# Second block: output weights of two column tiles in one panel, and filler pieces from step 6 on

**Trace summary.** The page is one execution under the profiler, slowest core; times in us unless marked ns, Lnnn a source line. Parts: engine busy times, 40 slices in busy tenths (PEclk is TensorE's granted clock), DMA queues, the critical chain, the costliest instruction groups (busy, mean ns, idle before and its releaser), DMA issues. The chain is left out here.

```text
span 3987.8 us, 46397 instructions
## 1 busy us (share of the span) xinstructions
PE 3732.7 (94%) x16604; PEld 2834.0 (71%) x16604; DVE 1839.9 (46%) x2070; ACT 1097.6 (28%) x1740; POOL 1351.6 (34%) x736
## 2 busy tenths in 40 slices
PE   6999999999997999999999995999899979999998
PEld 4666788887885666788887884777665658766666
DVE  6565123223154555213223154872666459446655
ACT  2334101112111333201112212123465221335542
POOL 1222344333342222334442342443322345333224
PEclk9999999999998999999999997999999989999999
DMA  4000111111123000111111123111111231111122
GB/s 138 27 27 27 46 54 45 49 43 32 38 77 102 27 27 27 49 52 45 48 45 38 35 66 111 46 43 32 36 29 30 80 105 48 32 36 34 33 69 85
DMA packets 68105, 200.75 MB, mean 50 GB/s; under 512 B 7888, under 2 KB 13264, under 8 KB 67408
## 3 DMA queue, kind: packets, MB, share of 16 engines
q1 hardware_dynamic: 55696, 153.94, 13.2%
q10 hardware_dynamic: 12224, 44.31, 3.0%
HBM read 177.24 MB, written 20.97 MB: 50 GB/s over the span
## 5 line engine op out<-in xcount | busy, mean ns | idle before, releaser
L479 POOL TENSOR_TENSOR Whi<-stage,b_credit 128x1024 fp32r<-128x1024 f32 (+2 forms) x364 | 575.2, 1580 | 2550.2 <-PE psA L436 1365.8
L436 PE MATMUL psA<-Hhi,Whi 128*128 128x512 f32 x2560 | 806.1, 396 | 33.3 <-DVE Hlo L2028 32.6
L436 PE MATMUL psA<-Hlo,Whi 128*128 128x512 f32 x2560 | 791.6, 391 | 0.0
L436 PE MATMUL psA<-Hhi,Wlo 128*128 128x512 f32 x2560 | 791.1, 390 | 0.0
L482 POOL TENSOR_TENSOR Wlo<-stage,Whi 128x1024 fp32r<-128x1024 f32 (+2 forms) x364 | 776.0, 2132 | 28.5
L436 PEld LDWEIGHTS psA<-Hhi,Whi 128*128 128x128 f32 x2560 | 480.1, 189 | 154.2 <-ACT Hhi L1927 36.5
L436 PEld LDWEIGHTS psA<-Hlo,Whi 128*128 128x128 f32 x2560 | 482.7, 189 | 101.5
L436 PEld LDWEIGHTS psA<-Hhi,Wlo 128*128 128x128 f32 x2560 | 482.5, 188 | 101.1
L417 PE MATMUL psT<-Hhi,Whi 128*128 128x512 f32 x1024 | 432.4, 422 | 75.9 <-DVE Hlo L1292 41.3
L417 PE MATMUL psT<-Hhi,Wlo 128*128 128x512 f32 x1024 | 410.0, 400 | 0.0
L417 PE MATMUL psT<-Hlo,Whi 128*128 128x512 f32 x1024 | 409.8, 400 | 0.0
(11 more groups left out here) (280 smaller groups left out, 4676.6 us busy)
## 6 DMA issues: line engine op xcount, KB each, us to landing
stage<-in_w SPq DMA_DIRECT2D x200, 512.0 KB, 3.5
stage<-in_w SPq DMA_DIRECT2D x100, 256.0 KB, 2.6
xs<-X ACTq DMA_DIRECT2D x4, 4096.0 KB, 13.9
stage<-in_w SPq DMA_DIRECT2D x32, 384.0 KB, 3.1
b_wk<-xs ACTq DMA_DIRECT2D x22, 512.0 KB, 3.3
b_wk<-in_x SPq DMA_DIRECT2D x8, 512.0 KB, 3.5
rope<-in_ropes ACTq DMA_DIRECT2D x4, 1024.0 KB, 10.0
stage<-in_w SPq DMA_DIRECT2D x32, 128.0 KB, 2.0
```

The costliest lines, as they stand in the source:

```text
L436: mm = pe.matmul(dst[h], w[:, cols], r[k][:, h * HALF:(h + 1) * HALF], start=first and k == order[0] and r is rhi and w is whi, stop=last ...
L479: pool.tensor_tensor(Whi[:, b, 0:n], stage[:, b, 0:n], s.credit[:, 0:1].broadcast_to([P, n]), ALU.add).then_inc(s.w_hi, 1)
```

**Timings so far.**

- time, median of 3 runs: 3995.48 us (3990.06 to 3997.67)
- the profiled execution, its own time: 3989.65 us
- its span in the profile: 3987.8 us
- busy: TensorE / VectorE / ScalarE / GpSimd: 94% / 46% / 28% / 34%
- last pair, step 8 to the last values, second layer: about 3841.4 to 3913.6 us
- output stage, second layer: about 3913.6 to 3971.6 us
- granted TensorE clock, mean: 0.976 of full speed

**Reference program.**

```python
def _layer(x, ...):
    h = _rms_norm(x, norm_g)
    (a, a_glu, z_conv, c_q, c_kv, k_rope, z_mla, u_sg, v_sg, z_sg) = jnp.split(h @ w_in, idx, axis=-1)
    y_conv = _conv_branch(a, a_glu, ...) * jax.nn.silu(z_conv)             # 256 features
    y_mla = _mla_branch(c_q, c_kv, k_rope, ...) * jax.nn.silu(z_mla)       # 8 heads, 512 features
    y_sg = _sgu_branch(u_sg, v_sg, ...) * jax.nn.silu(z_sg)                # 256 features
    y = jnp.concatenate([_rms_norm(y_conv, g_conv), _rms_norm(y_mla, g_mla), _rms_norm(y_sg, g_sg)], axis=-1)
    return x + y @ w_out                                                   # w_out is 1024 x 1024
```

**Modification.** It does three things, all in the second block. The "p" panels hold four row tiles of two neighbouring column tiles, 1024 columns in the place of 512, and there are 8 of them in the place of 16. The 16 "o" pieces stand at other places of the last pair: (6, 1) is the place behind the turns of step 6, (7, 0) the one ahead of those of step 7. Before there were two in each step from 8 to 15. The copies, splits and reloads that the "o" pieces need are moved to match.

```diff
-O_STEPS = {(8 + n // 2, n % 2): (O_ORDER[n // 2], n % 2) for n in range(2 * KT)}
+O_AT = ((6, 1), (7, 0), (7, 1), (8, 1), (9, 0), (9, 1), (10, 1), (11, 0), (11, 1), (12, 1), (13, 0), (13, 1), (14, 0),
+        (14, 1), (15, 0), (15, 1))
+O_STEPS = {at: (O_ORDER[n // 2], n % 2) for n, at in enumerate(O_AT)}
...
-    out += [(("p", j, half), 4, P) for half in (0, 1) for j in range(KT)]
+    out += [(("p", jj, half), KT, P) for half in (0, 1) for jj in range(KT // 2)]
...
-                    w = PAN2[("p", j, half)]
+                    w, part = PAN2[("p", j // 2, half)], slice(j % 2 * HALF, (j % 2 + 1) * HALF)
                     pe.wait_ge(s.w_split, L * NP + w + 3)
                     if n >= 4:
                         pe.wait_ge(*x_ready.upto(L + 1, n - 3))
-                    three_pass_half(pe, out_bank(n), env.Whi[:, w % 2], env.Wlo[:, w % 2],
+                    three_pass_half(pe, out_bank(n), env.Whi[:, w % 2, part], env.Wlo[:, w % 2, part],
                                     [Hhi[:, 2 + k] for k in range(4)], [Hlo[:, 2 + k] for k in range(4)], 4, P, half,
-                                    s.panel_begun, None if j else y_split).then_inc(out_filled.sem, 1)
+                                    None if j % 2 else s.panel_begun, None if j else y_split)\
+                        .then_inc(out_filled.sem, 1)
...
             def fill(L, i):      # ScalarE, last pair
-                if i in (2, 3, 4, 5):
-                    j = O_TILES[i - 2]
-                    act.activation(Hhi[:, j], X[:, j], ACT.Copy).then_inc(y_hi.sem, 1)
-                elif i == 6:
+                if i in (2, 4):
+                    for j in O_TILES[i - 2:i]:
+                        act.activation(Hhi[:, j], X[:, j], ACT.Copy).then_inc(y_hi.sem, 1)
+                elif i == 5:
                     act.wait_ge(*k_done.upto(L, 2 * M_HEADS))
...
-                elif i == 8:
+                elif i == 6:
                     act.wait_ge(*y_lo.upto(L, 4))
                     for j in O_TILES:
                         act.dma_start(X[:, j], xs_v[:, j]).then_inc(x_back[1].sem, 16)
...
             def fill(L, i):      # VectorE, last pair
-                if i in (3, 4, 5, 6):
-                    j = O_TILES[i - 3]
-                    dve.wait_ge(*y_hi.upto(L, i - 2))
-                    split_low(Hlo[:, j], X[:, j], Hhi[:, j]).then_inc(y_lo.sem, 1)
+                if i in (3, 5):
+                    for m in (i - 3, i - 2):
+                        j = O_TILES[m]
+                        dve.wait_ge(*y_hi.upto(L, m + 1))
+                        split_low(Hlo[:, j], X[:, j], Hhi[:, j]).then_inc(y_lo.sem, 1)
```

More of the change, by code:

```diff
@@ L2344, in _pack2 @@
         elif name[0] == "p":
-            w = w_out[2 * P:6 * P, i * P:(i + 1) * P]
+            w = np.concatenate([w_out[2 * P:6 * P, j * P:(j + 1) * P] for j in (2 * i, 2 * i + 1)])
         elif name[0] == "kr":
```

**Forecast.** In the output stage's second half TensorE waits for GpSimd's splits. Gains of 3.2 us there and 1.5 us from fillers make 4.7 us a layer, 9.4 us for two: 3995.5 falls to 3986 us, range 3978 to 3995 us.

**After the run.** New time over old: 0.9978, so close to no change.

The changed kernel takes 3985.56 us (median of 14 runs, 3974.42 to 3989.79) against 3992.56 us for the kernel before in the same comparison (14 runs): the medians lie 7.0 us apart. The ratio of the runs is 0.9978, 95% interval 0.9970 to 0.9985, that is 8.8 us less, or 6 to 12 us by the interval. A gain of 0.2%, 8 us, lies inside it. The profiled execution took 3986.29 us, its span is 3984.5 us.

A forecast was written before the change was run, and what follows sets the result against it.

The forecast's parts named there:

- the two outcomes with the largest chances: For the whole kernel's time: faster by over 0.2%, chance 0.55, and within 0.2%, chance 0.38.
- Hand-over of panels in the second half: Output stage, second half: TensorE no longer waits for GpSimd's splits, 0.51 us for each of four tiles, 2.0 us a layer.
- The room for the splits: Output stage: two splits at most 1.58 + 2.13 us, 0.5 us ahead of them, 4.3 us against 5.7 us of matmuls.
- First tiles: Output stage, first half: the first tiles follow the same hand-over of panels, which gains 1.2 us.
- The middle does not shrink, it only begins earlier: Output stage, where VectorE scales and splits the second half of the latent tiles: same length, earlier start.
- Fillers: Last pair: moved fillers gain 1.3 us idle time at steps 6, 7 and some waits, some 2 us; 1.5 us kept.
- the regrouped copies: Last pair: ScalarE copies two tiles at step 2 ahead of the last keys and issues five at step 5; costs 0.5 us.
- The feared hole at steps 6 to 8: Last pair: VectorE's addition at step 7 waits for reloads; TensorE idles 5 us, loses 6 us a layer; slower: 0.07.

**Why the prediction was right, and where it missed.**

The prediction said 3986 us, 4.7 us less in each layer. The median came out at 3985.56 us, 7.0 us below that of the kernel before (8.8 us by the ratio of the runs), and the two stretches that the change touches, the last pair of heads and the output stage, give 5.4 us a layer. The direction and the size held, the size in part by luck: the output stage gave 1.3 us a layer less than forecast and the pair 1.95 us more. The time of before, 3995.5 us, was the median of three runs, 3 us above that of the 14 runs it was compared with. And the gain is so close to 0.2% that the two outcomes with the largest chances can't be told apart.

**Main cause.** The kernel is faster for two reasons. Three filler products moved from steps 8, 10 and 12 of the last pair to steps 6 and 7, where TensorE was idle and waited: 3.45 us a layer. Over the pair TensorE is idle for 4.8 us in the place of 8.1 and busy for 90.2 us as before. With the moved fillers alone, and narrow panels, the kernel took 3983.25 us against 3991.02 us, and the pair 95.3 us in place of 98.4. And a panel of two column tiles takes GpSimd's splits off TensorE's chain in the output stage: 1.94 us a layer net. With the panels alone the kernel took 3988.06 us against 3991.02 us, and the output stage 55.5 us in place of 57.3. In these stretches the two parts add up; the times of the whole kernels are too rough to show it.

**Hand-over of panels in the second half: forecast 2.0 us, measured 2.9 us.** The mechanism was right: a split started only after the panel ahead had begun and took longer than one tile's matmuls, and with two tiles in a panel it no longer does. The forecast took 0.51 us for each of four tiles; it is 0.60 us for each of five (3.32 us a tile before, 2.72 after). The pace without the wait was taken too slow, 2.87 us a tile from a block of 24 matmuls. The room for the splits was taken too large: the forecast read 1.58 and 2.13 us as the most that the two splits of a wide panel take, but these are means over all shapes. For the last panel they took 1.90 and 2.74 us, and 5.2 us from the first matmul of the panel ahead, not 4.3, against 5.4 us of matmuls: the second split ended only 0.3 us before TensorE began the panel.

**First tiles: forecast 1.2 us, measured 1.0 us.** Right.

**"The middle does not shrink, it only begins earlier": failed.** It grew from 19.55 to 21.53 us in both layers, the mis-judged step of the prediction. VectorE works there without a break, and its operations with both inputs in SBUF stand still for as long as a GpSimd split runs beside them. A split of 1024 columns takes up to 2.73 us where one of 512 took 1.6 us, and holds one operation just the same. Two runs show it. With the splits cut to 16 columns, which leaves the rest of these weights unsplit, the middle fell to 12.7 us. With each wide split made in two operations it fell to 18.74 us, although GpSimd was busy for 16.66 us in it and not 14.13. That the busy share of VectorE is 100% there, in both kernels, hid this: against their lengths without splits beside them (0.68 us, and 2.73 us for the four scalings) VectorE's operations in it are longer by 8.9 us in the kernel before and by 10.8 us in the changed one, and the difference is the growth.

**Fillers: forecast 1.5 us a layer, measured 3.45 us, a term of the sum that was mis-sized.** The idle time was read from one window of 3 us (1.28 us). From the turns of step 6 to the scores of step 8 the kernel before needs 4.36 us without a filler, the changed one 10.59 us with three; at the 2.8 us that one takes, the fillers themselves are 8.4 us, so 2.2 us were saved. Before, TensorE was idle for 1.45 us of that stretch and the granted clock was 0.78 from 3837 to 3840 us; the changed kernel has no gap in it and a clock of 1.00. In steps 8 to 12 the kernel before needs 44.90 us and the changed one 34.50 us, 10.4 us less for three fillers less: another 2.0 us, 1.3 of them in step 8 and 0.4 each in steps 10 and 12. In steps 8 and 10 the kernel before has VectorE's emptying of the bank of the first filler, 0.70 us, on its chain, ahead of the second filler, and TensorE's waits for it over the pair fell from 1.3 to 0.6 us; the rest was not traced to a cause. Against both stands 0.8 us of delay up to step 6, where the clock of the changed kernel was at its lower level (0.50 and 0.55 from 3831 to 3837 us). Of the regrouped copies the forecast took off 0.5 us; with the regrouping and the wide panels but the fillers at their old places the pair took 98.8 us, 0.3 us more than before, and the kernel 3990.71 us against 3991.02 us.

**The feared hole at steps 6 to 8 did not come, though its first half did.** VectorE's first addition did wait for the reloads, 3.3 us, until 3845.55 us. TensorE was busy throughout from 3840 to 3849 us, because the second filler goes to another bank and the third, which needs the bank of the first, started only at 3847.50 us. The reloads ran at 356 to 416 GB/s meanwhile.

Still open is how the 2.2 us at steps 6 and 7 divide between idle time that was filled and the clock there. Over the whole pair the clock gave nothing: its mean was 0.98 before, 0.98 with the moved fillers alone (95.3 us) and 0.96 in the changed kernel (95.0 us).

**What to carry to other kernels.**

Where VectorE looks 100% busy beside GpSimd, compare one operation's length with its shortest in the trace: here 0.68 us against 2.88 us, and the engine was held rather than at work. A larger panel shortens a hand-over between engines, but it also makes each GpSimd operation a longer hold, so weigh both, stage by stage. Filler work should first go where TensorE waits for other engines, and the idle time there is read over the whole stretch between two points of the chain, together with the clock.

**What the runs showed of the hardware that was not expected.**

An operation of VectorE on 512 columns with both inputs in SBUF that runs into an operation of GpSimd ends 0.54 us after it, whatever the length of the hold (three cases in the changed kernel, where the operation took 2.01 to 2.88 us and not 0.68). An addition with one operand in PSUM took 0.68 us beside a split.

Parts that no run changed differ from run to run by as much as the effect studied. Step 1 of the last pair in the first layer is reached at 3067.98 us before, at 3072.74 us in the changed kernel, and between 3063.11 and 3072.74 us in all eight profiles, although every kernel is the same up to there. Part of it comes with the granted clock at the start of the attention, where TensorE has idle time: between 2840 and 2881 us the changed kernel falls behind by 2.9 us. The same window, before and then after:

```profile
2860.00:2865.00 5.00, 4.65 (x21) 3.44 (x22) 3.09 (x9) 2.89 (x9) 1.77 (x2) 1.00 0.30 79
```

```profile
2860.00:2865.00 5.00, 4.34 (x10) 2.57 (x11) 1.89 (x9) 2.30 (x7) 0.00 (x0) 0.55 0.29 79
```

1.00 is the level of 2.4 GHz and 0.55 nearly that of 1.2 GHz. A change worth 10 us of 3990 is therefore read from the lengths of its own stretches, which repeat between the two layers to 0.5 us or better, and not from the difference of two spans.
